# The last attention round written out, with the outputs turned ahead of its last two gate granules

## The diff under test

The last round leaves the loops of TensorE, VectorE and ScalarE and is written out. In it, the compressed products and the turning of the samples' outputs come before gate granules 22 and 23. Within it, ScalarE and VectorE split seven of the eight prompt pieces as the granules that read their place are done; VectorE multiplies the compressed branch of the samples with its gates for 14 heads, and takes the prompt's window product out of PSUM to be gated later. The third branch's gate of the last heads is taken out of PSUM after the first sample pieces. The first two output units change PSUM banks, so that the first can start before that. ScalarE rounds two granules more ahead of the first result, and issues the prompt's store before it waits for the samples' copy.

```diff
+        out_bank = lambda u: 2 - 2 * (u % 2)
...
+            def attention_round(i, last_round):
...
                 prompt_out(0).then_inc(m_full, 1)
-                z_part(22)
-                z_part(23)
-                m_bank(10)
...
+                if not last_round:
+                    z_part(22)
+                    z_part(23)
...
+                if not last_round:
+                    cmp_out()
                 pe.wait_ge(s_free, i * NSU + NSU)
                 prompt_out(1).then_inc(s_full, 1)
-            pe.wait_ge(m_free, B * NMU + 1)
-            pe.wait_ge(s_free, B * NSU + 1)
-            pe.wait_ge(ze_out, B * 3 + 1)
-            for br in (1, 2):
-                for b in range(B):
-                    last = tr(ps[:, 4 + 2 * (br - 1) + b // 4, b % 4 * P:(b % 4 + 1) * P], oS[:, br, b, :])
-            last.then_inc(os_full, 1)
+                if last_round:
+                    cmp_out()
+                    for br in (1, 2):
+                        if br == 2:
+                            pe.wait_ge(s_free, B * NSU + 1)
+                            pe.wait_ge(m_free, B * NMU + 1)
+                        for b in range(B):
+                            last = tr(ps[:, 4 + 2 * (br - 1) + b // 4, b % 4 * P:(b % 4 + 1) * P], oS[:, br, b, :])
+                    last.then_inc(os_full, 1)
+                    z_part(22)
+                    z_part(23)
+            with pe.Fori(0, B - 1) as i:
+                attention_round(i, False)
+            attention_round(B - 1, True)
...
             for n, (u, q) in enumerate(OUT_ORDER):
+                if u == 1 and q == 0:
+                    pe.wait_ge(ze_out, B * 3 + 1)
                 quarter(n)
...
+            AHEAD = 14
+            window_out = S[:, 0:512].rearrange("p (t q) -> p t q", t=2)
+            def gate_ahead():
+                for hb in range(2):
+                    bs = slice(4 * hb, 4 * hb + 4)
+                    z = zS[:, 0, 0:AHEAD].rearrange("p h (b s) -> p b h s", s=T)[:, bs]
+                    v.tensor_tensor(z, oS[:, 0, bs, 0:AHEAD * T].rearrange("p b (h s) -> p b h s", s=T), z, ALU.mult)
...
                 z_unit(1)
+                if last_round:
+                    gate_ahead()
+                    rest_prompt(0)
+                    rest_prompt(1)
                 dve.wait_ge(sexp_out, i * 5 + 5)
                 link(v.tensor_reduce(st(7), st(SSUM, 5), AX.X, ALU.add))
                 output(8, 1, st(7))
+                if last_round:
+                    rest_prompt(2)
+                    rest_prompt(3)
+                    rest_prompt(4)
...
                 dve.wait_ge(m_free, i * NMU + 9 + 1)
+                if last_round:
+                    rest_prompt(5)
+                    dve.wait_ge(s_full, B * NSU + 1)
+                    v.tensor_copy(window_out, two(6)).then_inc(s_free, 1)
                 dve.wait_ge(m_full, i * NMU + 10 + 1)
...
-            gate(0, groups[0])
-            rest_prompt(0)
             dve.wait_ge(os_full, 1)
             gates(1, groups[0])
             rest_sample(0)
-            rest_prompt(1)
             rest_sample(1)
-            gate(0, groups[1])
             gates(2, groups[1])
-            for q in range(2, 6):
-                rest_prompt(q)
-                rest_sample(q)
+            rest_sample(2)
+            rest_sample(3)
+            rest_prompt(6)
+            rest_sample(4)
+            rest_sample(5)
+            rest_sample(6)
+            dve.wait_ge(ze_out, B * 3 + 1)
+            v.tensor_tensor(zgP[:, 2], zgP[:, 2], window_out, ALU.mult)
             gate_denominator(B - 1, 2)
-            rest_prompt(6)
-            rest_sample(6)
             win_end(B - 1)
...
+            def lead_prompt(q):
+                act.wait_ge(w_used, HS + G_OUT - 8 + q + 1)
+                d, x = gated_prompt(q)
+                s.copy(hn_hi[d], x).then_inc(gp_hid, 1)
...
-                empty(25, NTU)
+                if last_round:
+                    lead_prompt(0)
+                    lead_prompt(1)
+                    empty(25, 26)
+                    lead_prompt(2)
+                    lead_prompt(3)
+                    empty(26, 28)
+                    lead_prompt(4)
+                    empty(28, NTU)
+                    lead_prompt(5)
+                    lead_out(0, 2)
+                    lead_prompt(6)
+                    lead_out(2, HS)
+                    act.wait_ge(ots_out, 1)
+                    lead_sample(0)
+                    lead_sample(1)
+                else:
+                    empty(25, NTU)
                 exp_z(2)
...
-                upto = min(16 * HALF, 2 * HALF * (n + 1) + HS + (3 if n else 7))
+                upto = min(16 * HALF, 2 * HALF * (n + 1) + HS + (3 if n else 9))
...
+                act.wait_ge(yp_out, n + 1)
+                act.dma_start(y_p[0, :, cols].rearrange("(t p) c -> p t c", p=P), ysb[n % 2][:, 0:2, :]).then_inc(y_stored[n % 2], 16)
                 act.wait_ge(y_free, n + 1)
-                act.dma_start(y_p[0, :, cols].rearrange("(t p) c -> p t c", p=P), ysb[n % 2][:, 0:2, :]).then_inc(y_stored[n % 2], 16)
```

More of the change, by code:

```diff
@@ L286, in build @@
         gp_hid = sem("gp_hid")
+        yp_out = sem("yp_out")
         ots_out, x2_out, y_full, y_free = sem("ots_out"), sem("x2_out"), sem("y_full"), sem("y_free")
@@ L903, in _ @@
             pe.wait_ge(hv_out, 14)
-            with pe.Fori(0, B) as i:
+            def attention_round(i, last_round):
                 t_at = [0]
@@ L1127, in _, with cmp_out @@
                 prompt_out(0).then_inc(m_full, 1)
-                z_part(22)
-                z_part(23)
-                m_bank(10)
[L1131 to L1134, removed]
+                if not last_round:
+                    z_part(22)
+                    z_part(23)
+                def cmp_out():
+                    m_bank(10)
+                    t_emptied("prompt_cmp", 0, 0)
+                    for t in range(2):
+                        last = mm(ps[:, 7, t * NP:(t + 1) * NP], pvst[0:PBK, :], pcTp[0:PBK, t, :])
+                    last.then_inc(m_full, 1)
+                if not last_round:
+                    cmp_out()
                 pe.wait_ge(s_free, i * NSU + NSU)
@@ L1166, in quarter @@
                             kt = (q * GPS + g) * GK + k
-                            last = products(ps[:, 2 * (u % 2) + t, 0:NT], granule(n * GPS + g, k, slice(t * P, (t + 1) * P)),
+                            last = products(ps[:, out_bank(u) + t, 0:NT], granule(n * GPS + g, k, slice(t * P, (t + 1) * P)),
                                             (hn_hi[:, kt, :], hn_lo[:, kt, :]), kt == 0, kt == KT - 1)
@@ L1450, in win_end, with gate, gates, rest_prompt @@
                 link(v.tensor_tensor(o, o, zgP[:, 2], ALU.add))
-            def main_step(i, later):
+            AHEAD = 14
[5 more added lines that the diff above has]
+                    v.tensor_tensor(z, oS[:, 0, bs, 0:AHEAD * T].rearrange("p b (h s) -> p b h s", s=T), z, ALU.mult)
+            def gate(br, heads):
+                cols, n = slice(heads.start * T, heads.stop * T), heads.stop - heads.start
+                for hb in range(2):
+                    bs = slice(4 * hb, 4 * hb + 4)
+                    o = oS[:, 0, bs, cols] if br == 0 else ps[:, 4 + 2 * (br - 1) + hb, :].rearrange("p (b c) -> p b c", b=4)[:, :, cols]
+                    z, dst = (a.rearrange("p h (b s) -> p b h s", s=T)[:, bs] for a in (zS[:, br, heads], (oadd if br else oTs)[:, heads]))
+                    ins = v.tensor_tensor(dst, o.rearrange("p b (h s) -> p b h s", s=T), z, ALU.mult)
+                link(ins)
+                if br:
+                    so_far = zS[:, 0, heads] if br == 1 and heads.stop <= AHEAD else oTs[:, heads]
+                    return v.tensor_tensor(oTs[:, heads], so_far, oadd[:, heads], ALU.add)
+            def gates(n, heads):
+                link(gate(1, heads))
+                gate(2, heads).then_inc(ots_out, 1)
+                dve.wait_ge(ots_out, n)
+            def rest_prompt(q):
+                dve.wait_ge(gp_hid, q + 1)
+                d, x = gated_prompt(q)
+                v.tensor_tensor(hn_lo[d], x, as_f32(hn_hi[d]), ALU.subtract)
+            def rest_sample(q):
+                dve.wait_ge(hn_hid, PIECES * (GATED - 1) + q + 1)
+                d, x = gated_sample(q)
+                v.tensor_tensor(hn_lo[d], x, as_f32(hn_hi[d]), ALU.subtract).then_inc(hn_out, 1)
+            def main_step(i, later, last_round=False):
                 st = lambda a, n=1: stat[:, a:a + n]
@@ L1598, in _ @@
             PER_MAIN = 28
-            with dve.Fori(1, B) as i:
+            with dve.Fori(1, B - 1) as i:
                 link.enter(i - 1, PER_MAIN)
                 main_step(i, True)
[L1602 to L1633, removed]
+            link.leave(B - 2)
+            main_step(B - 1, True, True)
             groups = slice(0, 4), slice(4, 14), slice(14, 16)
-            gate(0, groups[0])
-            rest_prompt(0)
```

(33 more changed lines are left out.)

## The program it belongs to

```python
def nsa_query(x, pos, g, w_qz, g_q):
    u = rms_norm(x, g) @ w_qz
    q = rope(rms_norm(u[..., :HD].reshape(B, T, N_KV, GRP, HEAD_DIM), g_q), pos)
    z = jax.nn.silu(u[..., HD:4 * HD]).reshape(B, T, N_BRANCH, N_HEADS, HEAD_DIM)
    gate = jax.nn.sigmoid(u[..., 4 * HD:]).reshape(B, T, N_BRANCH, N_HEADS, 1)
    return q, z * gate

def nsa_out(x, o3, zg, w_out):
    B, T = x.shape[:2]
    o = (o3.reshape(B, T, N_BRANCH, N_HEADS, HEAD_DIM) * zg).sum(axis=2)
    return x + o.reshape(B, T, N_HEADS * HEAD_DIM) @ w_out
```

## The kernel as it stood

| | |
|---|---|
| median of three runs | 1778.73 us (1777.08 to 1780.83) |
| the profiled execution, its own time | 1778.4 us |
| its span in the profile | 1776.6 us |
| TensorE (PE) busy | 1725.7 us (97%) |
| VectorE (DVE) busy | 903.3 us (51%) |
| ScalarE (ACT) busy | 677.1 us (38%) |
| GpSimd (POOL) busy | 1157.9 us (65%) |

### One profiled run, no edit

One profiled execution on the slowest core, in us unless ns is written; L12 is line 12 of the kernel. 1 busy time (PEld: TensorE's weight loads), 2 busy tenths in 40 slices (PEclk: granted clock), 3 DMA queues, 4 the chain that ended last, 5 costly groups with the idle time before them and its releaser, 6 DMA issues.

```text
span 1776.6 us, 41544 instructions
## 1 busy us (share of the span) xinstructions
PE 1725.7 (97%) x14518; PEld 1616.5 (91%) x14518; DVE 903.3 (51%) x1142; ACT 677.1 (38%) x1302; POOL 1157.9 (65%) x990
## 2 busy tenths in 40 slices
PE   8899999999999998999999999999999999998898
PEld 7899999999999997999999888888888888988898
DVE  5852422421432116463888856666757666575600
ACT  6433333333334344444544343333334332334333
POOL 4576666666666674877777666576666657665575
PEclk9999999999999999999999999999999999999899
DMA  7578887778788555665575487867768786775453
GB/s 213 165 248 264 258 266 251 261 261 269 245 264 263 180 162 191 199 219 186 176 242 144 155 252 224 256 214 242 223 196 251 217 260 205 250 219 174 151 177 101
DMA packets 275442, 386.11 MB, mean 217 GB/s; under 512 B 18775, under 2 KB 210668, under 8 KB 274796
## 3 DMA queue, kind: packets, MB, share of 16 engines
q1 hardware_dynamic: 268842, 372.97, 66.8%
q10 hardware_dynamic: 6500, 11.95, 2.0%
HBM read 375.46 MB, written 25.90 MB: 226 GB/s over the span
## 4 chain that ended last, share of the span: by engine, by line
PE 48%; POOL 23%; issue 21%; DVE 6%; POOLq 1%; ACT 1%; DMA 0%; ACTq 0%; DVEq 0%; SPq 0%
PE ps L673 42%; POOL w_lo L607 23%; PE ps L677 6%; DVE big L1430 1%; DVE big L1202 1%; DVE big L1370 1%; POOLq L606 1%; DVE big L1428 0%; DVE hn_lo L1196 0%; DVE big L1376 0%; DVE big L1381 0%; DVE big L1375 0%; DVE big L1374 0%; ACT wring L1918 0%; DMA big<-in_w_qz 0%
## 5 line engine op out<-in xcount | busy, mean ns | idle before, releaser
L607 POOL TENSOR_TENSOR w_lo<-wring,w_hi 128x512 fp32r<-128x512 f32 x672 | 921.6, 1377 | 390.4 <-ACT w_hi L1681 325.4
L673 PE MATMUL ps<-hn_hi,w_hi 128*128 128x320 f32 (+1 forms) x2960 | 946.9, 320 | 25.4 <-POOL w_lo L607 10.2
L673 PE MATMUL ps<-hn_hi,w_lo 128*128 128x320 f32 (+1 forms) x2960 | 918.6, 310 | 0.0
L673 PE MATMUL ps<-hn_lo,w_hi 128*128 128x320 f32 (+1 forms) x2960 | 918.5, 310 | 0.0
L673 PEld LDWEIGHTS ps<-hn_hi,w_hi 128*128 128x128 f32 (+1 forms) x2960 | 559.0, 189 | 52.7 <-issue 29.2
L673 PEld LDWEIGHTS ps<-hn_lo,w_hi 128*128 128x128 f32 (+1 forms) x2960 | 559.6, 189 | 1.9 <-issue 0.2
L673 PEld LDWEIGHTS ps<-hn_hi,w_lo 128*128 128x128 f32 (+1 forms) x2960 | 558.7, 189 | 0.4
L1681 ACT CAST w_hi<-wring 128x512 fp32r<-128x512 f32 x480 | 296.0, 619 | 521.8 <-PE ps L673 508.9
L613 POOL TENSOR_SCALAR w_hi<-wring 128x512 fp32r<-128x512 f32 x128 | 88.6, 692 | 129.0 <-PE ps L673 75.7
L318 ACT COPY big<-ps 128x512 f32<-128x512 f32 x160 | 86.8, 590 | 171.3 <-PE ps L677 170.0
L673 PE MATMUL ps<-big 128*32 128x512 f32 (+7 forms) x1216 | 136.2, 373 | 2.0 <-POOL big L634 0.9
(11 more groups left out here) (168 smaller groups left out, 1321.7 us busy)
## 6 DMA issues: line engine op xcount, KB each, us to landing
wring<-in_w_in_a SPq DMA_DIRECT2D x128, 512.0 KB, 4.1
big<-in_cache_kv SPq DMA_DIRECT2D x128, 512.0 KB, 5.8
wring<-in_cache_kv SPq DMA_DIRECT2D x192, 256.0 KB, 4.0
wring<-in_w_qz SPq DMA_DIRECT2D x128, 256.0 KB, 4.0
wring<-in_w_kv SPq DMA_DIRECT2D x48, 512.0 KB, 3.8
wring<-in_w_out_a SPq DMA_DIRECT2D x32, 512.0 KB, 3.7
wring<-in_w_qz SPq DMA_DIRECT2D x32, 512.0 KB, 4.2
wring<-in_state_win SPq DMA_DIRECT2D x64, 256.0 KB, 3.9
```

What stands on the lines that cost most here:

```text
L607: nc.gpsimd.tensor_tensor(w_lo[:, h], raw, as_f32(w_hi[:, h]), ALU.subtract).then_inc(split_out, 1)
L673: return nc.tensor.matmul(out, lhsT, rhs, start=start, stop=stop, **kw)
```

## Expected

TensorE was taken to set the end. Last head pair 5 us earlier, clock loss 1 us, third wait 2 us and store at most 0.2 us sum to about 8 us: 1770.7 us, range 1766.5 to 1775.5.

## On the chip

Run time stayed within half a per cent, down by 0.29%.

| | before | after |
|---|---|---|
| median, 19 runs each | 1777.12 us (1773.04 to 1783.39) | 1772.47 us (1768.66 to 1777.62) |
| ratio, after to before | | 0.9971, 95% interval 0.9962 to 0.9980 |
| span of the profiled execution | 1776.6 us | 1773.0 us |
| TensorE busy | 1725.7 us | 1724.5 us |

The kernel is 4.65 us faster by the medians. Single runs of one kernel differ by 9 to 10 us, so parts of the gain are read in the traces, from a mark that all of them have: the start of the reciprocal of the second gate branch in the last round, 15 us before the outputs start to be turned. Here is that mark in the timeline of VectorE, of the kernel before and then of the one after.

The account below looks back on a forecast made before the run.

Parts of the forecast that it names:

- TensorE is kept waiting three times behind the round: End of last attention round and projection start: TensorE, which sets the end, stands still 4.92, 2.77 and 2.18 us.
- The third wait goes: Wait for GpSimd's weight remainder, 2.18 us: two granules more split ahead of the first store remove it, 2 us.
- Six remainders and the gating taken from VectorE's work behind the turned outputs: Chain from first sample remainder to last head pair, 28 us: moving this VectorE work ahead takes 3.5 us off.
- The projection starts 1.5 us earlier: Output projection's start: 4.92 us wait shrinks, about 2.7 us new wait before the prompt product is given back; 1.5 us earlier.
- the strongest way to the other side: 2.7 us prompt-product wait drops clock, start no earlier, chain stays 28 us, written-out round adds waits: 1782 us; slower 0.06.
- The wait for the last head pair ends 5 us earlier: TensorE's 2.77 us wait before the last head pair ends 5 us earlier, about 2 us of it remaining.
- The clock loss behind that wait goes mostly: Behind the last head pair's wait, clock 0.62 for 4.5 us costs about 1.7 us; 1 us of it goes.
- The store's earlier issue: Issuing the store earlier gives 0.2 us at most.

## Afterwards

### Why the forecast of about 8 us less came out as about 5

The forecast was 1770.7 us, 8 us below the time before; the range of 1766.5 to 1775.5 us holds the measured 1772.47 us, 0.29% below the kernel before. The main cause of this outcome is that two parts of the change work against each other. TensorE turns the samples' outputs ahead of the last two gate granules instead of behind them, which has them turned 3.6 us earlier; VectorE's work moved into the round has them turned 5 us later. With TensorE's order undone alone, the products of the last two heads (the last head pair) come 4.08 us later and the ratio to the kernel before is 0.9988 instead of 0.9971. With VectorE's work put back alone, they come 2.71 us earlier and the ratio is 0.9963. With both undone the ratio is 0.9972 (0.9962 to 0.9982), the same as the change's, so the two together bring nothing that the times show.

Of the other parts one was undone alone: ScalarE rounds two granules more ahead of the first result. Without that the wait for GpSimd is back with 1.92 us and the stretch from the last head pair to the end is 2.30 us longer, in one trace. What the rest brings (the banks, the window copy, the prompt pieces that ScalarE splits early, the stores' order) is not shown: with both orders undone the kernel was 4.53 us faster than the kernel before by the medians, but its trace, counted from the start of the reciprocal of the second gate branch in the last round, was only 2.47 us shorter.

- *TensorE is kept waiting three times behind the round, and the change works on these waits.* Right. The waits of 4.92, 2.77 and 2.18 us became 2.29, 1.85 and none; but the wait ahead of the prompt product grew from 0.30 to 3.61 us.
- *The third wait goes, for 2 us.* Right: 2.30 us, in the one trace without the two granules.
- *Six remainders and the gating taken from VectorE's work behind the turned outputs shorten the way from the first projection granule to the last head pair by 3.5 us.* The way did shorten, from 28.04 to 24.96 us, 3.08 us less, but not by this work alone: with the work put back it takes 27.23 us, so that the work accounts for 2.27 us. The clock behind the first granule was 0.51 before and full after, which had no term in the forecast's sum. And the way counts only from the first granule; what the same work costs ahead of it is larger: with the work put back, the first granule comes at 17.89 instead of 22.87 us after the start of the reciprocal of the second gate branch.
- *The projection starts 1.5 us earlier.* This is the step that failed: it started 1.06 us later. The forecast had seen that the moved work stands ahead of the prompt product, with 2.7 us; it measured 3.16 us, since the two gating products took 2.22 us. Three things that follow had no term in its sum, though it named the first as the strongest way to the other side. The wait ahead of the prompt product, 3.61 us, drops the granted clock (0.69 over the next 5.5 us), so that the products take 5.57 us; with the gating moved behind them the wait was 1.92 us, the clock full, and they took 3.94 us. The delay goes on through the compressed product to the turned outputs, which come 4.98 us later than with VectorE's work left in its place. And ScalarE, which works in order, waits for granule 23 to round the weights of projection granule 3 before it rounds the first samples, which VectorE had gated 2 us earlier: VectorE idles 2.43 us, TensorE 2.29 us. (With the granules ahead of the outputs again VectorE idles only 0.43 us there, so it is the two new orders together that cost this.) With the samples rounded first both waits are gone, the first granule starts 2.44 us earlier, the last pair 2.51 us earlier, and the ratio to the kernel before is 0.9945 (0.9927 to 0.9963). So VectorE's work ahead and ScalarE's order are each shown by undoing it alone; the clock was not changed alone.
- *The wait for the last head pair ends 5 us earlier, with about 2 us of it left.* It ended 2.02 us earlier, the start's miss carried on; 1.85 us of it are left, as forecast.
- *The clock loss behind that wait goes mostly, 1 us.* Missed: the granted clock was 0.62 over the next 4.5 us before and after.
- *The store's earlier issue gives 0.2 us at most.* Not undone alone. Of the 2.71 us gained from the last head pair to the end, 0.41 us are left beside the two granules' 2.30 us.
- *The strongest way to the other side: the new wait drops the clock, the first start comes no earlier, the last pair's chain stays at 28 us and the written-out round adds waits.* The first two came true. The time fell all the same, since the way from the first granule to the last pair did get shorter and the third wait went. What the written-out round costs was not measured by itself.

The Trainium skill, in "SBUF — State Buffer", section "Who interferes with whom", says that a VectorE instruction with two inputs in SBUF contends with a GpSimd instruction that reads SBUF, and that the second to issue waits for the first. The traces agree. A sample remainder in the change, first behind a subtraction of GpSimd that had already begun, and then begun 0.09 us ahead of one, in VectorE's timeline:

```profile
1656.31 1.29 DVE L1508 TENSOR_TENSOR hn_lo<-big,hn_hi 128x128 fp32r<-128x128 f32 x1 [0.51 <-ACT hn_hi L1951]
...
1670.86 0.28 DVE L1508 TENSOR_TENSOR hn_lo<-big,hn_hi 128x128 fp32r<-128x128 f32 x1
```

and GpSimd's subtraction, which had begun 0.16 us before the first of them:

```profile
1656.15 1.30 POOL L609 TENSOR_TENSOR w_lo<-wring,w_hi 128x512 fp32r<-128x512 f32 x1 [0.51 <-ACT w_hi L1942]
```

The gating products have both inputs in SBUF and run beside GpSimd's subtraction for its last gate granule (1628.91 to 1630.63 us), and the two took 2.22 us; the forecast took their price, a little over 0.44 us each, from rows in which GpSimd did not stand in the way.

What stays open: how much of the 2.7 us that VectorE's moved work costs up to the last head pair is its own length and how much the clock that falls behind the longer wait, since moving the gating alone changed both. Also how much of the 4 us of TensorE's order is the order and how much the clock: the first granule comes only 1.41 us earlier by it (1.95 us with VectorE's work put back), and behind that granule the clock was full with the outputs first and 0.50 and 0.62 with the granules first.

### What to carry to other kernels

Ask of work that is moved off a tail not only what it shortens there but what it now stands ahead of: here six remainders and two products saved 2.3 us behind the first granule and cost 5 us before it, since two of the remainders and both products stood ahead of an output that TensorE waits for. Work of the engine that sets the end which nothing else waits for soon (the two gate granules) belongs behind the hand-over that starts the others; that alone brought the hand-over 3.6 us earlier. And in a queue that runs in order, a copy whose input is ready must not stand behind one that waits for another engine.

### What was not expected of the hardware

The granted clock behind a wait of the same length differed from run to run. The 1.85 us wait for the last pair was followed by a clock of 0.62 over 4.5 us in the change and with two granules fewer ahead, and by a full clock with ScalarE's samples first, with the gating moved later and with TensorE's order put back; the stretch from there to the end was 101.71 us in the change and 100.18, 100.25 and 100.18 us in the latter three. TensorE was busy all through the stretch shown below, of the kernel with ScalarE's samples first, in a window behind that wait:

```profile
1666.92:1671.42 4.50, 4.50 (x31) 4.50 (x32) 0.82 (x1) 1.86 (x4) 4.50 (x4) 1.00 0.23 68
```

The Trainium skill says in "TensorE: Matmul & The Clock Gate", Part 1 on the clock gate, that the granted clock has two levels, 1.2 and 2.4 GHz. The 0.62 is thus a mean over a stretch at both levels; the traces agree, as the lowest window read here has 0.50 and the highest 1.00. No edit of the latter three kernels touches the instructions behind the last pair, so we take the 1.5 us for chance, and a single trace can't be read closer than that behind a wait.
